# A decoder block on eight cores: the first stage as one list of steps, with three GLU chunks beside the own tiles

**Profiler page.** How to read it: one execution, slowest core, us unless ns; L and a number is a source line. 1 busy time by engine, 2 the same in 40 slices (tenths; PEclk the granted TensorE clock), 3 DMA queues, 4 the chain that set the end, 5 groups by cost and what they waited for, 6 DMA issues and landing times.

```text
span 1457.9 us, 26236 instructions; the slowest of 8 cores (1450.9 to 1457.9 us)
## 1 busy us (share of the span) xinstructions
PE 1344.8 (92%) x9152; PEld 723.1 (50%) x9152; DVE 688.2 (47%) x970; ACT 559.5 (38%) x1081; POOL 390.6 (27%) x490
## 2 busy tenths in 40 slices
PE   2978998999999999999599999889999999999997
PEld 1444554665665755765244444344444444444443
DVE  3768991365566566467444444663121333121122
ACT  3634332366676576575411111442111232111111
POOL 3749972144154165140000000322110110000000
PEclk9999999999999999999699999999999999999999
DMA  9485633122324215113915010905864212444111
GB/s 239 148 208 169 133 114 86 23 63 63 60 56 87 64 38 116 23 59 91 241 36 87 16 29 2 259 1 99 154 109 81 64 44 68 78 72 75 27 58 58
DMA packets 50832, 127.52 MB, mean 87 GB/s; under 512 B 7168, under 2 KB 24592, under 8 KB 50320
## 3 DMA queue, kind: packets, MB, share of 16 engines
q0 software_dynamic: 15456, 56.14, 22.6%
q1 hardware_dynamic: 33808, 64.45, 14.4%
q10 hardware_dynamic: 1440, 5.24, 1.1%
HBM read 155.06 MB, written 22.63 MB: 122 GB/s over the span
## 4 chain that ended last, share of the span: by engine, by line
PE 73%; issue 3%; DMA 3%; ACT 2%; DVE 2%; POOL 0%; DVEq 0%; SPq 0%; ACTq 0%; POOLq 0%
PE ps L332 58%; PE ps L1566 10%; DMA sT<-sn_d 3%; PE ps L1045 2%; PE ps L1023 2%; DVE tmp L1214 1%; ACT P L1115 1%; PE ps L1472 0%; ACT lnd L1133 0%; DVE t L1431 0%; DVE xs L1464 0%; DVE acc L1181 0%; ACT junk L1416 0%; ACT rb L1138 0%; ACT qT L1085 0%
## 5 line engine op out<-in xcount | busy, mean ns | idle before, releaser
L332 PE MATMUL ps<-h2T,wf 128*128 128x512 bf16 x1408 | 304.2, 379 | 1.9 <-ACT h2T L1479 1.9
L332 PEld LDWEIGHTS ps<-h2T,wf 128*128 128x128 bf16 x1408 | 137.7, 98 | 167.9 <-issue 2.0
L332 PE MATMUL ps<-hT_own,wq 128*128 128x512 bf16 x768 | 184.0, 389 | 7.2 <-PEq L278 4.0
L1605 DVE TENSOR_TENSOR aT<-sgf,ps 128x512 bf16<-128x512 f32 x88 | 60.5, 687 | 236.4 <-PE ps L332 236.4
L1566 PE MATMUL ps<-wf,aT 128*128 128x512 bf16 x704 | 153.4, 379 | 0.0
L1214 DVE SCALAR_TENSOR_TENSOR tmp<-ps,bias 128x256 f32<-128x256 f32 (+3 forms) x296 | 134.4, 494 | 40.3 <-PE ps L1023 29.4
L1579 ACT ACTIVATE sgf<-ps 128x512 f32<-128x512 f32 x88 | 52.5, 597 | 246.6 <-PE ps L332 246.6
L1115 ACT ACTIVATE P<-tmp 128x256 bf16<-128x256 f32 (+2 forms) x256 | 107.2, 465 | 82.5 <-DVE tmp L1214 79.4
L332 PE MATMUL ps<-hT_own,wglu 128*128 128x512 bf16 (+1 forms) x640 | 121.0, 343 | 3.1 <-DVE uT L740 3.1
L332 PE MATMUL ps<-hT_own,wgt 128*128 128x512 bf16 x512 | 118.1, 385 | 0.0
L332 PEld LDWEIGHTS ps<-hT_own,wq 128*128 128x128 bf16 x768 | 70.4, 99 | 95.1 <-issue 21.5
(11 more groups left out here) (132 smaller groups left out, 1789.5 us busy)
## 6 DMA issues: line engine op xcount, KB each, us to landing
wf<-w_f POOLq DMA_DIRECT2D x55, 512.0 KB, 5.6
wq<-w_qkv POOLq DMA_DIRECT2D x12, 768.0 KB, 9.4
xin<-x_own SPq DMA_DIRECT2D x16, 512.0 KB, 12.9
x<-x_own SPq DMA_DIRECT2D x16, 512.0 KB, 23.0
y<-x SPq DMA_DIRECT2D x16, 512.0 KB, 2.6
bias<-bias SPq DMA_DIRECT2D x12, 512.0 KB, 8.7
xin<-x_halo ACTq DMA_DIRECT2D x10, 512.0 KB, 5.7
u_d<-uT SPq DMA_DIRECT2D x8, 520.0 KB, 6.9
```

Source lines behind the costliest of these rows:

```text
L332: ins = e.matmul(out, l, r, start=(start and i == 0), stop=(stop and i == len(pairs) - 1))
L1605: e.tensor_tensor(out=self.aT[:, j, qq * 512:(qq + 1) * 512], in0=self.sgf[n % 2][:, :], in1=self.bank[self.p6_pair(n) + 1][:, :], op=ALU. ...
```

**Starting point.**

| | before |
|---|---|
| time of the profiled execution | 1459.48 us |
| its span on the slowest core (3) | 1457.9 us |
| spans of the eight cores | 1450.9 to 1457.9 us |
| granted TensorE clock, mean of core 3 | 0.980 |
| TensorE busy, whole span | 1344.8 us (92%) |
| first matmul of the first stage | 11.6 us |
| first stage, 0 to 225 us: TensorE busy, in stretches of 30 us | 7.1, 25.7, 23.7, 25.8, 24.1, 28.5, 29.0, then 11.0 of 15 |
| VectorE busy in the same stretches | 12.2, 20.9, 18.5, 22.8, 25.9, 28.7, 29.1, then 8.5 of 15 |

**Computes.**

```python
h = rms_norm(x, g_pre_mix)
z = h @ w_in                      # q, k, v, glu_in, z_ga, z_gc
# Conformer branch, the part that the first stage computes:
u, gate = split(glu_in + b_glu, 2)
u = u * sigmoid(gate)             # 1024 channels: 8 chunks of 128
u = depthwise_conv(u, w_dw, width=31, causal) + b_dw
u = silu(layer_norm(u, g_ln, b_ln))
y_conv = u @ w_conv_out + b_conv_out
merged = sigmoid(z_ga) * y_attn + sigmoid(z_gc) * y_conv
x = x + rms_norm(merged @ w_mix_out, g_post_mix)
x = x + rms_norm(swiglu_ffn(rms_norm(x, g_pre_ffn)), g_post_ffn)
```

**Patch.** One list of steps takes the place of the two orders; all engines walk through it. ("t", n) is a tile, ("g", c, tt) a GLU block, ("v", m) the quarter m of the convolutions. Three chunks, not two, have their GLU blocks between the own tiles, the first after four tiles. Of the convolutions, 21 quarters stand each behind a GLU block from (3, 1) on, and 11 behind the last block. Halo tiles are asked for seven tiles ahead (five before). There are three buffers uT and u8 (two before). The block weights of chunk 1 go from VectorE to GpSimd, the squares of the first 20 quarters from VectorE to ScalarE, the stores of those quarters from GpSimd's queue to ScalarE's, and of the last chunk half of the return comes over ScalarE's queue. Some semaphores are merged; the waits for the last stores stand in the second stage.

```diff
+        self.uT = [A.alloc("uT%d" % i, [128, NPH, HU + TP], BF16) for i in range(3)]
         self.u8 = [A.alloc("u8_%d" % i, [128, NPH, HU + TP], BF16) for i in range(2)]
+        self.u8.append(over(self.nc, "u8_2", [128, NPH, HU + TP], BF16, self.o_wq + 6144))
         self.wcv = [A.alloc("wcv%d" % i, [128, NPH * NM, 128], BF16) for i in range(2)]
...
         self.sg = [A.alloc("sg%d" % i, [128, 512], F32) for i in range(2)]
-        self.slots = [(c, tt) for tt in (0, 1, 2, 3, -1) for c in (0, 1)]
-        self.slots += [(c, tt) for c in range(2, KC) for tt in (0, 1, 2, 3, -1)]
+        own = [("t", 0), ("t", 1), ("t", 2), ("t", 3), ("g", 0, 0), ("t", 4), ("t", 5), ("g", 1, 0), ("t", 6),
+               ("t", 7), ("g", 2, 0), ("g", 0, 1), ("t", 8), ("t", 9), ("g", 1, 1), ("t", 10), ("t", 11), ("g", 2, 1),
+               ("g", 0, 2), ("t", 12), ("t", 13), ("g", 1, 2), ("t", 14), ("t", 15), ("g", 2, 2), ("t", 16),
+               ("g", 0, 3), ("g", 0, -1), ("g", 1, 3), ("g", 1, -1), ("g", 2, 3), ("g", 2, -1)]
+        self.steps = own
+        n, m = 17, 0
+        for c in range(3, KC):
+            for tt in (0, 1, 2, 3, -1):
+                self.steps.append(("g", c, tt))
+                if tt >= 0 and n < 32:
+                    self.steps.append(("t", n))
+                    n += 1
+                if (c, tt) != (3, 0) and m < 21:
+                    self.steps.append(("v", m))
+                    m += 1
+        self.steps += [("v", m) for m in range(21, 32)]
+        self.slots = [(x[1], x[2]) for x in self.steps if x[0] == "g"]
         self.slot_of = {ct: n for n, ct in enumerate(self.slots)}
-
-    def own_order(self):
-
-
-        out = [("t", n) for n in range(6)]
-        n = 6
...
         e.dma_start(out=self.xin[n % 6][:, :], in_=src).then_inc(*tk.dma_nth("xin", n % 6, n // 6, n))
+
+    def pA_back(self, e, c, groups, sem="u8"):
+
+        tk = self.tk
+        last = groups[-1]
+        for g in groups:
+            e.dma_start(out=self.u8[c % 3][:, g, :], in_=self.u_d[c % 2, CG * g:CG * g + CG].rearrange("c f t -> f c t")
+                        ).then_inc(*tk.dma(sem, c % 3, c) if g == last else tk.dma(sem, c % 3, c, g))
+
+    def pA_store(self, e, m):
+
+        tk = self.tk
+        e.wait_ge(*tk.at("cv", m // 4, m % 4))
+        for k in range(2):
+            e.dma_start(out=self.s_d[CG * (2 * m + k):CG * (2 * m + k + 1)].rearrange("c f t -> f c t"),
+                        in_=self.cst[m % 6][:, k * TP:(k + 1) * TP]
+                        ).then_inc(*tk.number("sd", (m,) if k else (m, "first"),
+                                              "sd%d" % (m % 6) if m < NPOOL else "sp%d" % (m % 6), 16))
 
     def pA_sync(self, e):
...
                 e.wait_ge(*tk.at("u8", c - 2))
-            e.dma_start(out=self.u_d[c % 2], in_=self.uT[c % 2][:, :, :]).then_inc(*tk.dma("ud", c % 2, c))
+            e.dma_start(out=self.u_d[c % 2], in_=self.uT[c % 3][:, :, :]).then_inc(*tk.dma("ud", c % 2, c))
+
+        def back(c):
             e.wait_ge(*tk.at("ud", c))
-            if c >= 2:
-                e.wait_ge(*tk.at("conv", c - 2, 3))
-            for g in range(NPH):
-                e.dma_start(out=self.u8[c % 2][:, g, :], in_=self.u_d[c % 2, CG * g:CG * g + CG].rearrange("c f t -> f c t")
-                            ).then_inc(*tk.dma("u8", c % 2, c) if g == NPH - 1 else tk.dma("u8", c % 2, c, g))
+            if c >= 3:
...
             self.pA_load(e, n)
-        e.dma_start(out=self.vecT[:, :, :].rearrange("p a b -> p (a b)"), in_=self.vecT_d).then_inc(*tk.dma("vec", 0))
-        e.dma_start(out=self.bdw[:, :], in_=self.bdw_d).then_inc(*tk.dma("bdw", 0))
-        e.dma_start(out=self.cmask[:, :], in_=self.cmask_d).then_inc(*tk.dma("cm", 0))
-        for n in range(6, 22):
-            self.pA_load(e, n)
-            if n == 11:
...
-        spread(0)
-        spread(1)
-        e.dma_start(out=self.bias[1][:, :, :].rearrange("p a b -> p (a b)"),
-                    in_=self.bias_d[weight_row(1)]).then_inc(*tk.dma("bias", 1, 1))
-        for c in range(2, KC):
-            taps(c)
-            spread(c)
+                e.dma_start(out=self.bdw[:, :], in_=self.bdw_d).then_inc(*tk.dma("bdw", 0))
+                e.dma_start(out=self.cmask[:, :], in_=self.cmask_d).then_inc(*tk.dma("cm", 0))
+        for c in range(KC):
+            out(c)
+            if 2 <= c + 1 < KC:
+                taps(c + 1)
+            back(c)
+            if c == 3:
+                e.dma_start(out=self.bias[1][:, :, :].rearrange("p a b -> p (a b)"),
+                            in_=self.bias_d[weight_row(1)]).then_inc(*tk.dma("bias", 1, 1))
         e.wait_ge(*tk.at("acc_sum"))
         e.dma_start(out=self.bias[0][:, :, :].rearrange("p a b -> p (a b)"),
                     in_=self.bias_d[weight_row(0)]).then_inc(*tk.dma("bias", 0, 0))
...
 
-        def store_and_add(c, q):
-
-            if True:
-                m = 4 * c + q
-                e.wait_ge(*tk.at("cv", c, q))
-                for k in range(2):
-                    e.dma_start(out=self.s_d[CG * (2 * m + k):CG * (2 * m + k + 1)].rearrange("c f t -> f c t"),
-                                in_=self.cst[m % 6][:, k * TP:(k + 1) * TP]
-                                ).then_inc(*tk.dma("sd", m % 6, m) if k else tk.dma("sd", m % 6, m, "first"))
-                if m >= NPOOL:
-                    return
-                for i, src in enumerate((self.cst[m % 6], self.csq[m % 4])):
-                    if i == 1:
-                        e.wait_ge(*tk.at("csq", m))
-                    if m > 0:
-                        e.wait_ge(*tk.at("usum", m - 1, i))
-                    e.tensor_tensor(out=self.usum[i][:, :], in0=src[:, :], in1=self.usum[i][:, :],
-                                    op=ALU.add).then_inc(*tk.inc("usum", m, i))
-
-        e.memset(self.ident[:, :], 0.0).then_inc(*tk.inc("id0"))
+        def add(m):
+            for i, src in enumerate((self.cst[m % 6], self.csq[m % 4])):
+                e.wait_ge(*(tk.at(self.csq_key(m), m) if i else tk.at("cv", m // 4, m % 4)))
+                if m > 0:
+                    e.wait_ge(*tk.at("usum", m - 1, i))
+                e.tensor_tensor(out=self.usum[i][:, :], in0=src[:, :], in1=self.usum[i][:, :],
+                                op=ALU.add).then_inc(*tk.inc("usum", m, i))
+
+        e.memset(self.ident[:, :], 0.0).then_inc(*tk.number("id0", (), "pw", 1))
         e.wait_ge(*tk.at("id0"))
         e.affine_select(out=self.ident[:, :], in_=self.ident[:, :], pattern=[[-1, 128]], compare_op=ALU.not_equal,
-                        fill=1.0, base=0, channel_multiplier=1).then_inc(*tk.inc("ident"))
+                        fill=1.0, base=0, channel_multiplier=1).then_inc(*tk.number("ident", (), "pw", 1))
+        load_wg(0)
...
-            if n in (1, 3, 5):
+            if n in (3, 5):
                 load_wg(n // 2)
         e.wait_ge(*tk.at("mask", NPH - 2))
         for q in range(4):
-            self.pA_weights(e, 0, q)
+            self.pA_weights(e, q)
         load_wg(3)
+        for q in range(4, 8):
+            self.pA_weights(e, q)
+        load_wg(4)
+        power(19)
+        load_wg(5)
         e.wait_ge(*tk.at("us0", 1))
-        for c in range(2, KC + 2):
-            if c + 2 < KC:
-                load_wg(c + 2)
-            if c in (5, 6):
-                u = c - 5
+        for step in self.steps[self.steps.index(("g", 3, 0)):]:
+            if step == ("g", 4, 0):
+                load_wg(6)
+            if step == ("g", 5, 0):
+                load_wg(7)
+            if step in (("g", 5, 2), ("v", 25)):
+                u = 0 if step[0] == "g" else 1
+                if u == 1:
+                    e.wait_ge(*tk.at("conv", 5, 3))
                 e.dma_start(out=self.wq[u][:, :, :], in_=self.w_qkv[weight_row(u)]).then_inc(*tk.dma("wq", u, u))
-            for q in range(4):
-                n = self.halo_tile(c, q) if c < KC else None
-                if n is not None and n + 2 < 32:
-                    power(n + 2)
-                if c >= 3:
-                    store_and_add(c - 3, q)
-        for q in range(4):
-            store_and_add(KC - 1, q)
+            if step[0] == "t" and step[1] + 3 < 32:
+                power(step[1] + 3)
+            if step[0] == "v" and 0 < step[1] <= NPOOL:
+                add(step[1] - 1)
+            if step[0] == "v" and step[1] > NPOOL:
+                self.pA_store(e, step[1] - 1)
+        self.pA_store(e, 31)
...
-                glu(step[1], step[2])
-        for c in range(2, KC):
-            for tt in (0, 1, 2, 3, -1):
-                glu(c, tt)
-                if self.halo_tile(c, tt) is not None:
-                    transposes(self.halo_tile(c, tt))
-            conv(c - 2)
-        conv(KC - 2)
-        conv(KC - 1)
+                conv(step[1])
...
+        def square_conv(m):
+            e.wait_ge(*tk.at("cv", m // 4, m % 4))
+            if m >= 4:
+                e.wait_ge(*tk.at("usum", m - 4, 1))
```

(207 more changed lines are left out.)

32 lines of the change are left out of this document (11 added, 21 removed).

**Estimate beforehand.** TensorE should bound the first stage and does only in part. Terms of 11 + 5 + 3 = 19 us gave a forecast of 1439 us, between 1429 and 1451.

**Effect.** The kernel needs nearly the same time, 0.47% less.

The changed kernel took 1450.47, 1451.92 and 1452.28 us, and the kernel before, measured beside it, 1458.41 us (the median of five); the ratio is 0.9953, with a 95% interval from 0.9935 to 0.9971. It is faster by about 6.8 us where 19 us were forecast, and 1452 us lies just outside the range of 1429 to 1451 us. The profiled execution took 1450.47 us, with a span of 1448.9 us on core 3.

A forecast was written before the change was run, and what follows sets the result against it.

The forecast's parts named there:

- 11 us for a third chunk beside the own tiles: Own part of the first stage: still ends at about 76 us with three more GLU blocks, 11 us less behind it.
- 3 us at the tail: End of first stage: eleven quarters left instead of eight, last chunk back from memory over two queues; 3 us gained.
- 5 us for the middle: Quarters between GLU blocks and earlier halo loads: of 6.9 and 7.4 us of waits on TensorE, 5 us come back.
- should hold: VectorE, full up to 210 us, gives up 20 squares and four 1.63 us weight blocks, so the faster pace holds.
- The adverse case that the forecast named: First stage: eight GpSimd weight blocks delay halo tiles and quarters wait for data; 20 us of new waits, 1459 us.

**Why the prediction was wrong.**

**The main cause of the measured outcome.** The change gained 6.8 us, all of it between the own tiles and the last GLU block, and it needs two of its parts together: the quarters of the convolutions between GLU blocks, and their squares and stores on ScalarE. With both, the ratio to the kernel before is 0.9953. With the quarters in groups of four (and the block weights behind the evacuations) it was 1.0038, and with the squares and stores back on VectorE and GpSimd it was 1.0064: either step back costs more (12 and 16 us) than the whole change gained. What the kernel takes with both put back and the rest of the change kept is not known. The 19 us that were forecast did not come since their largest term, 11 us for a third chunk beside the own tiles, was nothing: with two chunks there as before, and the rest of the change kept, the ratio was 0.9960, though TensorE had a new wait of 8.3 to 8.8 us there. A second term, 3 us at the tail, came out as a loss of about 1 us. The third, 5 us for the middle, measured about 9 us and made up for part of this.

**The term of 11 us failed.** The forecast had the own part end at 76 us still, with twelve GLU blocks in it and not nine. It ended at 87.5 us. By about 94.5 us both kernels had done the same amount of work on TensorE. Before it had twelve long GLU blocks (512 positions), 21 tiles and two quarters behind it, after it had thirteen long blocks and 17 tiles; with 3.46 us for a block, 0.44 for a tile, 1.1 for a quarter and 0.4 for each of three short blocks, that is 54 us both times. The step took the total of the idle time ahead of the transposes (35.4 us) for room, and did not look where it lay. In the kernel before, 22.9 us of it lay before the first GLU block, 4.7 us between that block and 76 us, and 7.8 us behind. The transposes of the kernel before in the first 29 us:

```profile
L530 PE MATMUL ps<-identb,xsp 128*128 128x128 bf16 x48 | 5.9, 308 | 22.9 <-DVE xsp L720 14.3 <-ACT hT_own L622 8.0 <-DVE hT_own L728 0.6
```

From 30 to 60 us TensorE was busy 25.7 of 30 us before already, 28.1 after. What lies earlier could not be used, as the first block did not start sooner for standing behind four tiles and not six. It starts at 27.1 us on core 3 (28.6 before), and at 26.4 us in the median of the cores (25.9 before). VectorE of the changed kernel there:

```profile
22.73 1.28 DVE L736 SCALAR_TENSOR_TENSOR xsp<-xin,stat,gbc 128x1024 bf16<-128x1024 f32 x1 [0.37 <-POOL stat L463]
...
24.98 1.28 DVE L736 SCALAR_TENSOR_TENSOR xsp<-xin,stat,gbc 128x1024 bf16<-128x1024 f32 x1 [0.97 <-POOL stat L463]
26.18 0.68 DVE L744 COPY hT_own<-ps 128x1024 bf16<-128x1024 bf16 x1
```

The last of these rows evacuates the fourth tile, and the scale of the sixth stands ahead of it in VectorE's order. So a block after four tiles still waits for the sixth, whatever TensorE's list says. The scale waits for GpSimd's power, the power for ScalarE's sum of squares, and ScalarE had waited for loads of own tiles 12.1 us by 30 us; the DMA engines were 99% busy from 15 to 30 us.

**What the new order cost in the own part.** Three short GLU blocks (32 positions), each between two long ones, leave TensorE idle for 2.1, 1.8 and 1.8 us, since all blocks take turns in two pairs of PSUM banks and a pair comes free only when ScalarE and VectorE have read it. Two blocks behind them took 3.3 us longer at the lower of TensorE's clocks. With banks of their own for the short blocks, the ratio went from 0.9953 to 0.9909 and the second stage started 4 us earlier; part of the rest turned into a wait of 3.8 us for the weights of chunk 3 on the core looked at. The forecast had not named these gaps, though the kernel before showed one of 2.1 us at the same place.

**The term of 5 us for the middle had part of its mechanism right and was too small.** The last GLU block ended 8.2 us earlier on core 3, and 8.9 us in the median, though one quarter more (1.1 us) stood ahead of it, 21 and not 20. The forecast named the wait for evacuated quarters, and it went: ahead of the last GLU block it was 6.9 us before and is nothing after. These are the two waits of the kernel before, on core 3:

```profile
98.45 4.01 PE L332 MATMUL ps<-u,wcv 128*128 128x256 bf16 x20 [3.61 <-ACT cst L645]
...
124.71 2.35 PE L332 MATMUL ps<-u,wcv 128*128 128x256 bf16 x20 [3.25 <-ACT cst L645]
```

The two quarters behind the first of them took 4.01 us at the lower clock (granted clock 0.94 from 90 to 120 us) where 2.35 is usual, which the forecast had not counted and which went too, as did 1.0 us of waits between GLU blocks. The other named cause, earlier halo loads, did not help: from 95 us to the last GLU block the waits for halo tiles went from 3.9 to 5.4 us, and with five tiles ahead and not seven the ratio was 0.9960. And the forecast had counted the shift of squares and stores as a help ("should hold"), where the runs show it as a condition: without it the kernel is slower than before by 0.64%.

**The term of 3 us for the tail failed.** It rested on eight quarters behind the last GLU block before and eleven after, with the last chunk's way back from memory split over two queues. In the kernel before, twelve quarters stand there: 20 of 32 are placed ahead. So the tail lost one quarter of work and gained none. From the last GLU block to the second stage it took 30.2 us before and 30.8 us after on core 3, and 30.1 and 31.2 us in the median of the cores' own differences. With the split the last chunk was back later, and not earlier: its third quarter starts 19.1 us behind the last GLU block before and 21.2 us after, in the median. The second half is asked for on ScalarE, in its place behind the evacuation of quarter 25, and while ScalarE issues the four loads it evacuates nothing. The changed kernel, core 3, then the return of the kernel before over one queue:

```profile
203.84 2.52 SPq L396 DMA_DIRECT2D u<-u_d  x4
208.97 0.62 ACTq L396 DMA_DIRECT2D u<-u_d  x1
209.62 3.53 ACTq L396 DMA_DIRECT2D u<-u_d  x3
213.36 1.57 ACT L649 ACTIVATE cst<-ps,bdw 128x256 bf16<-128x256 f32 x4 [3.71 <-issue]
...
214.34 1.25 PE L332 MATMUL ps<-u,wcv 128*128 128x256 bf16 x10 [2.24 <-ACT cst L649]
219.88 1.26 PE L332 MATMUL ps<-u,wcv 128*128 128x256 bf16 x10 [2.32 <-DMA u<-u_d]
```

```profile
213.61 5.17 SPq L414 DMA_DIRECT2D u<-u_d  x8
```

The last load is issued 15.2 us behind the last GLU block on this core (12.6 before; 14.3 and 12.4 in the median). Besides, on this core a quarter there took 2.34 us and not 1.26, behind a wait of 2.0 us (granted clock 0.94 from 180 to 210 us). No run put the return back on one queue, so what the split costs by itself is not shown.

**The adverse case that the forecast named** had the weight blocks on GpSimd hold back the halo tiles with 20 us of new waits. Such waits exist: a scale on VectorE took 3.36 us and not 1.28 beside them in the changed kernel, but on TensorE the waits for halo tiles did not grow in total (5.4 us, 7.4 before).

**What to carry to other kernels.**

Before work is moved into idle time, find when the idle time ends and what the first moved piece still waits for in the order of every engine: a total of waits over a stage is not room in it. Count from the code which pieces stand behind a point before pricing the stretch behind it. When one list drives several engines, a spread order on the busiest engine pays only if the side work fits beside it on the others; here the same spread order went from a gain to a loss when squares and stores were back on VectorE, which was then full, and on GpSimd. A second queue for a transfer helps only if the engine that issues on it gets there earlier. A short piece between two long ones that take turns in two buffers hides nothing of the buffer's release, so give it a buffer of its own or put other work beside it.

**What the runs showed of the hardware.**

A VectorE instruction can stand still for several instructions of GpSimd on end. With two chunks beside the own tiles, a VectorE operation on 128x32 bf16 elements, 0.2 us elsewhere, ran from 68.42 to 77.21 us, beside four weight blocks of GpSimd from 67.87 to 77.16 us, and TensorE lost 8.3 us to it on core 3 (8.3 to 8.8 us over the cores). It is not always so: the same operation took 0.23 us in the changed kernel beside such a row of weight blocks, and 2.47 us, the length of one weight block, with the short blocks in banks of their own. In the changed kernel, a scale and a sum that overlap take longer than at their shortest. A scale and a sum at their shortest, then the overlapping pair:

```profile
96.70 1.28 DVE L736 SCALAR_TENSOR_TENSOR xsp<-xin,stat,gbc 128x1024 bf16<-128x1024 f32 x1
...
102.57 1.16 POOL L476 TENSOR_TENSOR usum<-cst,usum 128x512 f32<-128x512 bf16 x1
...
153.10 2.04 DVE L736 SCALAR_TENSOR_TENSOR xsp<-xin,stat,gbc 128x1024 bf16<-128x1024 f32 x1
154.02 2.14 POOL L476 TENSOR_TENSOR usum<-csq,usum 128x512 f32<-128x512 bf16 x1
```

The Trainium skill, page "SBUF — State Buffer", section "SBUF: two separate sides", says that VectorE, in an instruction with two inputs in SBUF (or in a mode that uses two ports), and GpSimd contend for a shared pair of ports under an exclusive lock, which whoever starts first holds for the whole instruction. The trace agrees for the pair above, 2.04 and 2.14 us where 1.28 and 1.16 are usual. By a lock for one instruction, the small operation would have waited for one weight block, which takes 2.3 us here (9.29 / 4); it ended with the fourth, so the measurement goes beyond that rule, and why VectorE did not get in between was not tried.
